# Gated delta rule: the state update moves from VectorE to TensorE and ScalarE

**Profiler page.** One profiled execution on the slowest core, in us unless ns is written; L12 is line 12 of the kernel. 1 busy time (PEld: TensorE's weight loads), 2 busy tenths in 40 slices (PEclk: granted clock), 3 DMA queues, 4 the chain that ended last, 5 costly groups with the idle time before them and its releaser, 6 DMA issues. The chain is left out here.

```text
span 2247.7 us, 39299 instructions
## 1 busy us (share of the span) xinstructions
PE 2119.7 (94%) x15176; PEld 1725.9 (77%) x15176; DVE 1551.4 (69%) x1752; ACT 1163.9 (52%) x1327; POOL 408.4 (18%) x344
## 2 busy tenths in 40 slices
PE   5999999789979999999689999999999999999997
PEld 2677788667768887878568888888888888888885
DVE  4655425466744444643489888988888998888897
ACT  5233233222323444412167677767767777776775
POOL 5100033232310000014211111110111110111211
PEclk9999999899989999999789999999999999999998
DMA  8445468222132332653489999999999999999997
GB/s 311 156 155 163 140 145 271 94 75 88 64 105 90 104 101 100 206 185 108 174 311 359 390 387 381 386 382 382 392 382 383 384 382 381 395 383 384 381 379 279
DMA packets 278001, 579.76 MB, mean 258 GB/s; under 512 B 17176, under 2 KB 71773, under 8 KB 274813
## 3 DMA queue, kind: packets, MB, share of 16 engines
q1 hardware_dynamic: 268525, 552.41, 68.5%
q0 software_dynamic: 4752, 17.30, 2.9%
q10 hardware_dynamic: 4608, 8.39, 1.0%
HBM read 527.46 MB, written 50.59 MB: 257 GB/s over the span
## 5 line engine op out<-in xcount | busy, mean ns | idle before, releaser
L2792 PE MATMUL ps<-whigh,xeT 128*128 128x512 f32 x2048 | 656.8, 394 | 1.5 <-DVE xeT L2964 1.5
L2972 DVE TENSOR_TENSOR wlow<-hT,whigh 128x2048 fp32r<-128x2048 f32 x192 | 432.3, 2287 | 63.9 <-ACT whigh L2896 63.9
L2792 PEld LDWEIGHTS ps<-whigh,xeT 128*128 128x128 f32 x2048 | 385.8, 188 | 80.9 <-issue 1.9
L2792 PE MATMUL ps<-wlow,xeT 128*128 128x512 f32 x1024 | 399.7, 390 | 0.0
L2896 ACT ACTIVATE whigh<-hT 128x2048 fp32r<-128x2048 f32 x192 | 358.5, 1910 | 10.4 <-PE ps L2792 10.4
L2792 PE MATMUL ps<-whigh,hidT 128*128 128x512 f32 x1024 | 327.8, 391 | 0.0
L2972 DVE TENSOR_TENSOR wlow<-oaT,whigh 128x2048 fp32r<-128x2048 f32 x96 | 216.8, 2288 | 41.3 <-ACT whigh L2896 41.3
L2972 DVE TENSOR_TENSOR wlow<-obT,whigh 128x2048 fp32r<-128x2048 f32 x96 | 218.1, 2287 | 21.2 <-ACT whigh L2896 21.2
L2792 PEld LDWEIGHTS ps<-whigh,hidT 128*128 128x128 f32 x1024 | 192.2, 188 | 40.4
L2792 PEld LDWEIGHTS ps<-wlow,xeT 128*128 128x128 f32 x1024 | 193.3, 189 | 38.1
L2792 PE MATMUL ps<-wlow,hidT 128*128 128x512 f32 x512 | 199.4, 390 | 0.0
(11 more groups left out here) (332 smaller groups left out, 3234.1 us busy)
## 6 DMA issues: line engine op xcount, KB each, us to landing
hT<-in_w_down SPq DMA_DIRECT2D x66, 1024.0 KB, 10.3
obT<-in_w_up SPq DMA_DIRECT2D x64, 1024.0 KB, 10.4
hT<-in_w_up SPq DMA_DIRECT2D x64, 1024.0 KB, 8.2
hT<-in_w_gate SPq DMA_DIRECT2D x62, 1024.0 KB, 10.9
oaT<-in_w_down SPq DMA_DIRECT2D x62, 1024.0 KB, 8.5
oaT<-in_w_gate SPq DMA_DIRECT2D x34, 1024.0 KB, 10.2
obT<-in_w_gate SPq DMA_DIRECT2D x32, 1024.0 KB, 8.1
oaT<-in_w_ada SPq DMA_DIRECT2D x20, 1024.0 KB, 8.4
```

Of the source, the lines that this page charges most:

```text
L2792: mm = pe.matmul(out, lhs[x], rhs[y], start=start and i == 0, stop=stop and i == 2)
L2972: dve.tensor_tensor(wlow[slot][:, :], raw[(FIRST + x) % RAW_SLOTS], whigh[slot][:, :].bitcast(F32), ALU.subtract).then_inc(low_done, 1)
```

**Starting point.**

- median of three runs: 2251.71 us (2250.05 to 2253.5)
- the profiled execution: 2249.66 us
- its span, first to last instruction: 2247.7 us
- mean granted TensorE clock in it: 0.972 of full speed
- PE busy in the span: 2119.7 us (94%)
- DVE busy: 1551.4 us (69%)
- ACT busy: 1163.9 us (52%)
- POOL busy: 408.4 us (18%)

**Computes.**

```python
def step(S, xs):
    q_i, k_i, u_i, w_i, qk_i, g_i = xs
    v_new = u_i - jnp.einsum("bhck,bhkv->bhcv", w_i, S)
    o = (jnp.einsum("bhck,bhkv->bhcv", q_i * jnp.exp(g_i)[..., None], S)
         + jnp.einsum("bhij,bhjv->bhiv", qk_i, v_new))
    g_last = g_i[..., -1:]
    S = (S * jnp.exp(g_last)[..., None]
         + jnp.einsum("bhck,bhcv->bhkv", k_i * jnp.exp(g_last - g_i)[..., None], v_new))
    return S, o
```

**Change tried.** ScalarE takes over the state. `keep_state` copies the k-v product from PSUM to the state tile, and then scales the new state by the decay of the following step into a new tile `decayed` (one for each direction). From step 1 on, `scan_kv` first multiplies `decayed` with the 128 x 128 identity into the PSUM region, and the product of k and v is accumulated on top, so that PSUM holds the finished state. `scan_state` is taken out of VectorE's program. In ScalarE's program keep_state of step 6 and of step 0 stand on either side of keep_w, step 1 behind keep_kt, and step lv + 1 behind the transposed inverse of level lv, ahead of make_vb.

```diff
--- before.py
+++ after.py
@@ -1122,6 +1122,7 @@
         invT = [sb(f"invT{i}", [P, 2, TPG, CHUNK]) for i in range(2)]
         state = [spare[:, 4 * SEQ + d * TOK:4 * SEQ + (d + 1) * TOK].rearrange("p (i c) -> p i c", i=NCHUNK) for d in range(2)]
         junk = sb("junk_d", [P, P])
+        decayed = [sb(f"decayed{d}", [P, P]) for d in range(2)]
         ssqo = sb("ssqo", [P, TPG])
         mso = sb("mso", [P, TPG])
         ro = sb("ro", [P, TPG])
@@ -1155,6 +1156,7 @@
         vnew_done = [sem(f"vnew_done{d}") for d in range(2)]
         kv_ps = [sem(f"kv_ps{d}") for d in range(2)]
         state_done = [sem(f"state_done{d}") for d in range(2)]
+        decayed_done = [sem(f"decayed_done{d}") for d in range(2)]
         read_ps = sem("read_ps")
         o_ps = sem("o_ps")
         osq_done = sem("osq_done")
@@ -1461,12 +1463,16 @@
                             pe.wait_ge(kd_done, 2 * n + 2)
                             pe.wait_ge(u_sb[d], n + 1)
                         pe.wait_ge(vnew_done[d], n * NC1 + i)
+                    if i >= 1:
+                        for d in range(2):
+                            pe.wait_ge(decayed_done[d], n * (NC1 - 1) + i)
+                            pe.matmul(ps[:, 6 + d, P:2 * P], ident, decayed[d][:, :], start=True, stop=False, skip_group_check=True)
                     for turn_over in range(2):
                         for d in range(2):
                             t, half = place(chunks(d)[i])
                             part = HALVES[(d + turn_over) % 2]
                             mm = pe.matmul(ps[part, 6 + d, P:2 * P], kd[n % 2][d][half, t, part], vnew[n % 2][d][half, t, :],
-                                           start=True, stop=True)
+                                           start=i == 0, stop=True, skip_group_check=True)
                             if turn_over == 1:
                                 mm.then_inc(kv_ps[d], 1)
 
@@ -1592,6 +1598,20 @@
                             act.wait_ge(mso_done, n)
                         act.activation(junk[:, :], ps[:, 3, t * P:(t + 1) * P], ACT.Square, accum_out=ssqo[:, t:t + 1]).then_inc(osq_done, 1)
 
+                def keep_state(n, i):
+                    for d in range(2):
+                        act.wait_ge(kv_ps[d], n * NC1 + i + 1)
+                        if i == 0 and n >= 1:
+                            act.wait_ge(read_ps, n)
+                        act.activation(state[d][:, i + 1, :], ps[:, 6 + d, P:2 * P], ACT.Copy).then_inc(state_done[d], 1)
+                    if i + 1 < NC1:
+                        for d in range(2):
+                            c = chunks(d)[i + 1]
+                            tt = n % GROUPS * TPG + c // 2
+                            act.wait_ge(state_done[d], n * NC1 + i + 1)
+                            act.activation(decayed[d][:, :], state[d][:, i + 1, :], ACT.Copy,
+                                           scale=tab[:, ETOT + c % 2, tt, head(n, d):head(n, d) + 1]).then_inc(decayed_done[d], 1)
+
                 def make_vb(n, d):
                     act.wait_ge(tokv_ps, n + 1)
                     if n >= 1:
@@ -1605,20 +1625,26 @@
                 inverse_turned(0, 0)
                 for n in range(NU + 2):
                     solve, scan, tail = n < NU, 1 <= n <= NU, n >= 2
+                    if tail:
+                        keep_state(n - 2, 6)
                     if scan:
                         keep_w(n - 1)
+                        keep_state(n - 1, 0)
                     if tail:
                         squares(n - 2)
                     if solve:
                         keep_kt(n)
-                        inverse_turned(n, 1)
-                        inverse_turned(n, 2)
-                        make_vb(n, 0)
-                        inverse_turned(n, 3)
-                        make_vb(n, 1)
-                        inverse_turned(n, 4)
-                        if n + 1 < NU:
-                            inverse_turned(n + 1, 0)
+                    if scan:
+                        keep_state(n - 1, 1)
+                    for lv in range(1, LV):
+                        if solve:
+                            inverse_turned(n, lv)
+                        if scan:
+                            keep_state(n - 1, lv + 1)
+                        if solve and lv in (2, 3):
+                            make_vb(n, lv - 2)
+                    if n + 1 < NU:
+                        inverse_turned(n + 1, 0)
 
             @block.vector
             def _(dve):
@@ -1679,21 +1705,6 @@
                         dve.wait_ge(ws_ps[d], n * NC1 + i)
                         dve.tensor_tensor(vnew[n % 2][d][half, t, :], vnew[n % 2][d][half, t, :], ps[half, 6 + d, 0:P],
                                           ALU.subtract).then_inc(vnew_done[d], 1)
-
-                def scan_state(n, i):
-                    for d in range(2):
-                        c = chunks(d)[i]
-                        dve.wait_ge(kv_ps[d], n * NC1 + i + 1)
-                        kv = ps[:, 6 + d, P:2 * P]
-                        if i == 0:
-                            if n >= 1:
-                                dve.wait_ge(read_ps, n)
-                            dve.tensor_copy(state[d][:, 1, :], kv).then_inc(state_done[d], 1)
-                        else:
-                            tt = n % GROUPS * TPG + c // 2
-                            dve.scalar_tensor_tensor(out=state[d][:, i + 1, :], in0=state[d][:, i, :],
-                                                     scalar=tab[:, ETOT + c % 2, tt, head(n, d):head(n, d) + 1], in1=kv,
-                                                     op0=ALU.mult, op1=ALU.add).then_inc(state_done[d], 1)
 
                 def mask_y(n, lv):
                     if lv < LV - 1:
@@ -1726,22 +1737,16 @@
                     solve, scan, tail = n < NU, 1 <= n <= NU, n >= 2
                     if scan:
                         keep_u(n - 1, 0)
-                    if tail:
-                        scan_state(n - 2, 6)
                     if scan:
                         keep_u(n - 1, 1)
                     if tail:
                         scan_vnew(n - 2, 7)
-                    if scan:
-                        scan_state(n - 1, 0)
                     if solve:
                         mask_y(n, 0)
                     if scan:
                         scan_vnew(n - 1, 1)
                     if solve:
                         inverse(n, 0)
-                    if scan:
-                        scan_state(n - 1, 1)
                     if tail:
                         mean_square(n - 2)
                     for lv in range(1, LV):
@@ -1753,8 +1758,6 @@
                             make_xT(n + 1)
                         if solve:
                             inverse(n, lv)
-                        if scan:
-                            scan_state(n - 1, lv + 1)
                         if lv == 1 and n + 1 < NU:
                             near_part(n + 1)
                         if lv == 2 and tail:
```

**Outcome.** Change in run time: +1.4%.

The changed kernel takes 2283.62 us (median of three runs, 2279.43 to 2286.72) against 2251.71 us: 1.014 times, with an interval of 1.0111 to 1.0169. That is 32 us more, where 26 were forecast over this median. The profiled execution is the slowest of the three, 2286.72 us with a span of 2285.0; its span is 37.3 us longer than that of the kernel before, and the growth lies in the delta rule.

A forecast was written before the change was run, and what follows sets the result against it. TensorE and the ring of its matmuls with VectorE's subtraction and mask were both nearly closed; six units at 3.8 us (22.8), unit 1 1.8, last scan 2.0: 26.6 more, 2276.3 profiled, 2278 as a median, range 2262 to 2297.

The forecast's parts named there:

- Level 3, the main term: Ahead of out_turn: vb(1) stands behind keep_state(4), which waits for the k-v product; +2.5 us a unit, TensorE idle about 2.2.
- The identity's price: Four fp32 records of identity products per scan step on TensorE: 0.43 us, bounds 0.23 to 0.56.
- Level 0, no cost: First solve level: the identity's 0.43 us hides in VectorE's 0.72 us delay of the mask; 0 passed on.
- Level 1: Product 0.43 us late behind the identity, about 0.2 of VectorE's wait before the mask saved: +0.25 us a unit.
- Step 6: Head of the next unit: +0.43 us for the identity, less about half of L1455's 0.49 wait for VectorE's state: +0.2.
- level 2: keep_state(3) ahead of vb(0) on ScalarE delays the transposed inverse, so the update of level 3 comes +0.45 us later.
- Level 4: TensorE is dense there, so the identity's whole price is added: +0.43 us a unit.
- Unit 1: The unit without out_turn and mean square: 1.8 us more, against 3.8 in each of the six full units.
- rival A: Granted clock falls in the new hole ahead of out_turn: 3.5 us a unit, 2299 in all six, 2289 in half; chance 0.14.
- the prediction's own sign: If the units' granted clock drops below 1.00 more often than now, rival A was the better account.
- rival B's second half: TensorE's holes marked "issue" move with the schedule and may shrink, 5 us; the whole rival: 2266 us, chance 0.13.
- Rival C: Faster: VectorE's place in the ring of matmuls, subtraction and mask is the bound, ScalarE keeps up; 15 us less, 2236; chance 0.09.

**Why the prediction was right, and where it wasn't.**

Its number was 6 us low, 3 against the second median of the changed kernel, and its range held. Its main step was right, several others weren't, and two large terms that it had put at nothing nearly cancelled, so that the closeness of the number is in part luck. The stretches of a unit, in us, each from the start of one row to the start of the next. The first and the last kernel are shown in the unit above; the other three in a unit without a hole (of small loads from 546.93, of the identity alone from 495.84, of vb first from 464.99). Small loads stands for the kernel before without its holes.

| stretch | before | small loads | identity alone | vb first | after | after - before | predicted |
|---|---|---|---|---|---|---|---|
| update 0 to update 1 | 4.07 | 3.78 | 3.78 | 3.74 | 3.65 | -0.42 | 0 |
| update 1 to update 2 | 3.34 | 3.36 | 4.02 | 4.02 | 4.02 | +0.68 | +0.25 |
| update 2 to update 3 | 3.67 | 3.66 | 3.99 | 4.23 | 4.24 | +0.57 | +0.45 |
| update 3 to out_turn | 1.24 | 1.24 | 1.64 | 1.65 | 3.92 | +2.68 | +2.5 |
| out_turn to make_u | 7.58 | 7.57 | 8.41 | 8.41 | 11.01 | +3.43 | +0.43 |
| make_u to the next update 0 | 6.92 | 6.93 | 7.25 | 7.24 | 7.24 | +0.32 | +0.2 |
| sum | 26.82 | 26.54 | 29.09 | 29.29 | 34.08 | +7.26 | +3.8 |

(Before has a hole of 0.46 marked issue in the first stretch.)

**Level 3, the main term: right.** 3.75 us were worked out from the update to out_turn (the terms add up to 3.77), 3.92 were measured: 0.63, identity 0.64, 0.50 to the copies, 0.91 copies and scalings, vb 1.14, and 0.10. The mechanism is shown by the kernel with vb first, which has neither the hole nor the fall of the clock. One detail of the forecast missed: ScalarE doesn't run inverse, copies, scalings and vb without idle time; it stands for 1.64 us ahead of the copies, and that is the heart of the hole.

**The identity's price: mis-sized.** 0.43 us were taken, inside bounds of 0.23 to 0.56; it is 0.64 ahead of the k-v product. The rows are a stream of one tile shape, and they stream 16 columns where the identity streams 128. Four records on their own, between groups of 64*64, cost more: about 0.145 us from record to record ((0.71 - 0.275) / 3, with 0.275 as the duration of one), and 0.2 from the start of the last to the next group. Where the same shape follows, four records cost 0.49 (the transposes at 569.16 to the identity at 569.65 above). How much of the 0.145 is the columns isn't separated. The kernel before had a row of just this situation, at 0.59 us, above the bound of 0.56 that was taken from L1299:

```profile
554.44 0.66 PE L1304 MATMUL ps<-ident,cqkv 128*128 128x128 f32 x4
555.03 0.45 PE L1468 MATMUL ps<-vnew,obT 64*64 64x128 f32 x8
```

The Trainium skill, "TensorEngine Tiling (Array Packing)", Key Properties, says that a change of tiling mode drains TensorE. The trace is in line with it: 0.64 with a change of shape behind the group against 0.49 without one, though the two groups aren't the same instruction. The figure of 81 ns a matmul that the prediction quoted from the Trainium skill, "TensorE: Matmul & The Clock Gate", Back-to-back issue gap, is for a stream; the trace's short group has 0.145 us a record, and 0.64 a step where 0.32 was worked out from it.

**Level 0, no cost: right**, and the kernel with the identity alone shows the cover: the mask's wait takes it up.

**Level 1: the cover wasn't there.** The prediction took 0.2 of VectorE's relief off the identity's price in level 1. But the update of level 2 now waits 0.23 us for ScalarE's inverse instead of 0.23 for VectorE's mask, and the level grew by 0.68, the whole identity. With the identity alone, where VectorE keeps the state, it grew by 0.66. The waits of the kernel before show that the two had been equally late (waiter, releaser, us in total, times, longest; L1414 is the update):

```profile
PE ps L1414 <- DVE xb L1702: 4.8, 13, 0.9
PE ps L1414 <- ACT invT L1571: 3.5, 11, 0.6
```

And in the kernel after:

```profile
PE ps L1416 <- ACT invT L1577: 8.0, 24, 0.6
```

13 waits for the mask and 11 for the inverse, 8.3 us, have become 24 for the inverse, 8.0 us, and 2 for the mask, 1.1 us. With the identity alone they are 22 and 3, so it is the identity that makes the inverse the last input. And without the identity, VectorE's relief alone leaves the level at 3.41 us (523.19 to 526.60): there it changes only the name of the last input.

**Step 6 and level 2: the mechanism right, the sizes off.** Step 6 grew by 0.32, half of the identity's 0.64. The stretch had 0.46 of waits that VectorE's relief alone takes away (6.92 to 6.46), so there the cover exists: about 0.3, where 0.2 was taken. The identity's price is what was too low. Level 2 grew by 0.57: 0.33 with the identity alone, and 0.24 more where ScalarE's inverse is late, the wait of 0.48 that was forecast.

**Level 4** grew by 0.84 (7.57 to 8.41) where 0.43 were forecast, more than the identity's 0.64. What the rest is stays open.

The identity alone thus costs an undisturbed unit 2.55 us (29.09 - 26.54). Outside of its main term the prediction had 1.3, and vb first has 2.3 there (0.66, 0.57, 0.84 and 0.31, less 0.04 in level 0). Unit 1 grew by 3.7 us (25.04 to 28.73), not 1.8, and a step of the last scan by 0.50, not 0.33:

```profile
671.42 0.68 PE L1469 MATMUL ps<-decayed,ident 128*128 128x128 f32 x4 [0.57 <-DVE vnew L1706]
...
674.03 0.68 PE L1469 MATMUL ps<-decayed,ident 128*128 128x128 f32 x4 [0.57 <-DVE vnew L1706]
```

2.61 us instead of 2.11.

**The clock: rival A came true.** It had a chance of 0.14 and 3.5 us a unit; it happened behind all six holes of this execution and five of six of the other, at 1.4 to 2.6 us a unit. By the prediction's own sign, A was the better account of the clock. The prediction argued from one hole of 2.35 us that had left the clock alone. One case of two was thin ground for leaving it out of the sum.

**What cancelled it: rival B's second half.** The kernel before lost time in three units to holes marked issue and to one fall of the clock: the units of 29.19, 31.01 and 31.79 us against 26.83. With the changed queue these holes are mostly gone, and the three units grew by 5.5, 2.2 and 2.6 us instead of 7.3 each.

The sum of the profiled execution, by the runs: the delay ahead of out_turn 6 x 2.27 = 13.6; the clock 11.2 (out_turn to make_u, against 8.41, and 7.94 in the last unit); the identity and ScalarE's lateness in level 2 about 2.7 in five units and 2.3 in the last (28.03 with vb first, 25.72 with small loads), 15.8; unit 1 3.7; the last scan 3.5; less 10.1. The 10.1 are what the holes and the clock took from these units before, 13.4 (171.8 us in all, against 5 x 26.54 + 25.72; its rows marked issue in them add up to 9.9, and the fall of the clock to 3.5), less 3.3 that the changed kernel's own smaller holes take, by the same subtraction. Together 37.7, of the 37.3 that the span grew. No run here switches the holes of the kernel before off by themselves. In the prediction's terms: the hole was 15 and is 13.6; the rest was 11.6 and is 23.0, as the identity was priced too low; the clock and the vanished holes were 0 and are +11.2 and -10.1.

**Rival C**, that VectorE's place in the ring is the real bound, held only if vb(1) doesn't hold out_turn and the identity falls into TensorE's waits. vb first meets the first condition and is 11 us slower than the kernel before, so the second one fails: as a forecast C is refuted. Its mechanism is there in part: without the identity, two stretches that wait for VectorE become shorter by 0.44 and 0.46 us a unit. But no kernel with the complete computation turned that into time: the mean square later took 2249 us, the state on GpSimd 2253. In both, holes marked issue stand on TensorE as before; that they are what takes the gain is likely and not shown.

**What to carry to other kernels.**

Work that is moved to an engine with idle time stands in that engine's order: before moving it, ask what is queued behind it and what the moved instruction waits for, since here four small instructions in the wrong place cost two thirds of the loss and their own duration only little of it. When a wait is to go, list the waits of that instruction by all its releasers: where a second one is about as frequent, as here with 13 and 11, removing the first may gain nothing. Work that is taken off a waiting engine can also be paid for elsewhere in the same unit, so compare stretch by stretch and in units without holes, not by the length of one unit. And price a short burst between other shapes from rows of just that situation, not from a long stream.

**What the runs showed of the hardware.**

- A hole of the same length doesn't always cost the clock. Holes of 2.20 to 2.21 us were followed by a fall of the granted clock in eleven of twelve cases in two executions of the changed kernel, and in four of six in the kernel without identity. One of 2.35 us left it at 1.00 in the kernel before, while one of 2.23 us in the kernel with the state on GpSimd was followed by a fall. What else decides is open. Filling the hole with idle matmuls kept 1.00 in all units.
- Four fp32 records with 128*128 weights cost 0.64 us ahead of a group of 64*64 tiles, eight with 128*64 weights 0.58, and neither accumulation nor its absence changes that.
- TensorE's unexplained holes shrink when the loads at that time are smaller (2.59 to 1.49 us, 2.35 to 1.68, 1.82 to 1.27), and the kernel is 7 us faster with the same work on TensorE.
- On GpSimd a 128x128 product takes 0.40 us and a sum 0.46 in the record, where a 128x512 product takes 1.05: a quarter of the size isn't a quarter of the time.
